# Moving the last modulation column sum and the last pieces' sums at two joints of a two-block kernel

## Chip, cores and metric

The kernel runs on one core of a Trainium2 chip. The metric is the device time of one execution in microseconds, the median over runs. Engines are named as in the profile: PE is TensorE, PEld its weight loads, DVE VectorE, ACT ScalarE, POOL GpSimd, SP SyncE.

## What is computed

Two transformer-like blocks follow each other on x of shape (1, 512, 1024), all in float32. Cut to what matters here:

```
first block:
  mod = silu(c) @ w_cond + b_cond         # six vectors of 1024: shift_m, scale_m, gate_m, shift_f, scale_f, gate_f
  h   = rmsnorm(x, g_mix_pre) * (1 + scale_m) + shift_m
  q, k, v, u = split(h @ w_in)            # 8 heads of stick-breaking attention, 4 pooling groups
  mix = concat(attention, pooling) @ w_out
  x   = x + gate_m * rmsnorm(mix, g_mix_post)
  h   = rmsnorm(x, g_ffn_pre) * (1 + scale_f) + shift_f
  f   = (silu(h @ w_gate) * (h @ w_up)) @ w_down          # hidden width 2816
  x   = x + gate_f * rmsnorm(f, g_ffn_post)
second block:
  x = x + hybrid_mixer(rmsnorm(x, norm_mix_w_2))          # chunked state-space scan, short convolution, gates
  x = x + swiglu(rmsnorm(x, norm_ffn_w_2))
  out = rmsnorm(x, final_norm_w_2)
```

## The kernel before

All activations are held with the channels on the partitions: a tensor of 1024 channels is eight tiles (k = 0 to 7) of 128 x 512 tokens. Every float32 product is made of three fast passes: a weight unit (128 output channels, up to 1024 input channels) is loaded by SyncE into one of four slots of raw; ScalarE rounds it into its high half whi (hi, line 1069); GpSimd subtracts for the low half wlo (lo, line 484); activations are split in the same way (h2h and h2l, h3h and h3l, mixh and mixl), and TensorE sums whi x high, whi x low and wlo x high in PSUM (unit, line 542; strip, line 560, does the same for one k and one half of the tokens, 256 columns). Units are numbered through the whole program: 16 to 23 are the output projection (U_OUT), 24 to 67 gate and up of the first block (U_GU1), 68 to 99 its down projection (U_DN1), 100 onwards the second block (U_SC).

Nothing schedules at run time: each engine has its instruction order written out by hand, in one function per engine, and semaphores hold the orders together (wait_ge, then_inc). An instruction that waits holds up everything behind it on its engine.

**Modulation.** VectorE multiplies w_cond row tiles by silu(c) and adds them up in macc (mod_unit, line 1602; unit n has m = n // 8 for the six vectors). mod_sum(m), line 592, lets TensorE sum macc over the partitions: eight float32 matmuls of one column, which run as 16 passes, into columns of PSUM bank PR[3]. mod_sum(5), for gate_f, stands in line 760 between out_first (first output unit, bank 0) and the units 17 to 19 of banks 1 to 3 (line 761 on). VectorE waits for it (msum_done 6), adds the bias to mod (line 1737), clears ssum (line 1755) and only then adds up squares; TensorE waits for mod ahead of unit 19, which overwrites bank 3.

**Output pieces.** Output tiles 0 to 3 come as whole pieces, tiles 4 to 7 as two half pieces each (PIECES_OUT, twelve pieces; piece 8 to 11 are the second half of tiles 4 to 7). For each, ScalarE squares it into sq and copies it to mix1 (keep, line 1251, out_piece, line 1256), and VectorE adds the square to ssum (add_piece, line 1745 on). The down projection has nine pieces; piece 8 is the second half of the last tile.

**The joints.** Between the output projection and gate/up (first joint, q = 0 and 1 for the two halves of the tokens), and between the down projection and the second block (second joint, q = 2 and 3), each half goes through this chain: TensorE sums ssum over the partitions (mix_sum, line 567); ScalarE makes rsqrt by ln and exp (mix_rms); VectorE's half_x (line 1583) does, for k = 0 to 7, a gate step into PSUM (line 1595) and one instruction later the residual step x = x + step (line 1590); ScalarE squares x into sqx (x_squares, line 1102); TensorE sums the squares (x_sum, line 572; in the first joint spread over the strips by SUMS_OUT, whose keys are (strip unit j, k) of the second half and whose values are the squares summed behind that strip); ScalarE makes the second rsqrt (x_rms); VectorE's half_h (line 1556) makes the full h (line 1566), ScalarE rounds it (split_half, line 1110), VectorE (GpSimd for k = 5 and 7) subtracts for the low half (line 1576 or 1578), and TensorE starts the next strips (line 782 on for h2, first_units, line 862, for h3). half_x and half_h take a function beside(k) that is called behind step k: by it other pieces are put between. The second halves of the last pieces, mixes 10 and 11 and down piece 8, must be squared and added before the mix_sum of the other half.

## Time and profile before

| | before |
|---|---|
| time, median of 3 runs | 1733.77 us (1731.59 to 1736.16) |
| profiled execution: time | 1734.22 us |
| profiled execution: span, first to last instruction | 1732.4 us |
| TensorE busy | 1692.5 us, 98% |
| VectorE / ScalarE / GpSimd busy | 734.0 / 707.8 / 785.0 us |
| mean granted clock of TensorE | 0.989 of full |
| DMA, mean over the span | 107 GB/s |

The granted clock is 1.00 at 2.4 GHz and 0.50 at 1.2 GHz. A timeline row gives the start and the duration in us, engine, line, operation, output and input tiles, their shape, and how many instructions are merged (x16); in brackets the idle time of the engine before it and what ended it. Successive instructions of an engine overlap a little in their records, so that pitches (start to start) are shorter than durations.

### The profile page before, as it was taken

The page shows a single profiled execution, that of the slowest core. Times are in us where ns is not written, and L with a number is a line of the kernel's source. Part 1 is how long each engine was busy: PE and PEld are TensorE (multiplying, and loading weights), DVE is VectorE, ACT ScalarE, POOL GpSimd, SP SyncE. Part 2 cuts the span into 40 slices and gives each one's busy share as a digit, 9 for nine tenths or more (in the row PEclk, how much of TensorE's full clock was granted, in tenths as well). Part 3 has the DMA queues.
Part 4 walks back from the last instruction along what each step waited for, and adds up shares of the span by engine and source line. Part 5 has one row for each costly group of instructions (what it writes and reads, how often), then busy time and mean ns, then how long its engine had stood idle before and what let it go on. Part 6 is the DMA issues. An engine that isn't in the chain of part 4 may idle for free.

```text
span 1732.4 us, 22044 instructions
## 1 busy us (share of the span) xinstructions
PE 1692.5 (98%) x8046; PEld 1377.0 (79%) x8046; DVE 734.0 (42%) x1120; ACT 707.8 (41%) x952; POOL 785.0 (45%) x612
## 2 busy tenths in 40 slices
PE   4999999999999999999999999999999999999998
PEld 3777698888888889888888888887888788888887
DVE  4576825111110026567768778676013222222002
ACT  2655536222223345433534545445223544333232
POOL 0533234444446653543434434445444444444763
PEclk8999999999999999999999999999999999999999
DMA  8544312322323323332332232322333222332332
GB/s 314 190 151 157 123 64 71 116 89 97 97 74 87 96 85 122 123 109 86 101 106 99 96 110 94 101 86 85 98 100 132 96 87 95 97 97 72 93 91 73
DMA packets 54132, 184.61 MB, mean 107 GB/s; under 512 B 5904, under 2 KB 8208, under 8 KB 53680
## 3 DMA queue, kind: packets, MB, share of 16 engines
q1 hardware_dynamic: 54064, 183.67, 32.2%
q8 instruction: 46, 0.75, 0.2%
q14 instruction: 22, 0.18, 0.0%
HBM read 179.39 MB, written 4.26 MB: 106 GB/s over the span
## 4 chain that ended last, share of the span: by engine, by line
PE 92%; DVE 4%; ACT 1%; DMA 1%; issue 1%; SPq 0%; DVEq 0%; ACTq 0%
PE PR L549 26%; PE PR L550 26%; PE PR L553 26%; PE PR L563 2%; PE PR L564 2%; PE PR L565 2%; PE AX L947 1%; DMA cond<-wcond 1%; DVE macc L1613 1%; PE AX L681 1%; PE AX L951 1%; PE AX L707 1%; PE AX L936 1%; PE AX L576 1%; PE AX L691 1%
## 5 line engine op out<-in xcount | busy, mean ns | idle before, releaser
L489 POOL TENSOR_TENSOR wlo<-raw,whi 128x512 fp32r<-128x512 f32 (+1 forms) x600 | 778.8, 1322 | 895.9 <-ACT whi L1075 895.9
L1075 ACT ACTIVATE whi<-raw 128x1024 fp32r<-128x1024 f32 x288 | 301.6, 1051 | 151.5 <-PE PR L553 132.4
L549 PE MATMUL PR<-h3h,whi 128*128 128x512 f32 x608 | 245.5, 404 | 0.0
L550 PE MATMUL PR<-h3l,whi 128*128 128x512 f32 x608 | 240.4, 395 | 0.0
L553 PE MATMUL PR<-h3h,wlo 128*128 128x512 f32 x608 | 154.1, 395 | 0.0
L549 PE MATMUL PR<-h4h,whi 128*128 128x512 f32 x351 | 139.4, 397 | 0.0
L550 PE MATMUL PR<-h4l,whi 128*128 128x512 f32 x351 | 138.6, 395 | 0.0
L553 PEld LDWEIGHTS PR<-h3h,wlo 128*128 128x128 f32 x608 | 114.2, 188 | 27.6
L549 PEld LDWEIGHTS PR<-h3h,whi 128*128 128x128 f32 x608 | 114.3, 188 | 26.7 <-issue 1.2
L550 PEld LDWEIGHTS PR<-h3l,whi 128*128 128x128 f32 x608 | 114.4, 188 | 26.4 <-issue 1.0
L549 PE MATMUL PR<-h2h,whi 128*128 128x512 f32 x320 | 126.7, 396 | 0.0
L550 PE MATMUL PR<-h2l,whi 128*128 128x512 f32 x320 | 126.4, 395 | 0.0
L549 PE MATMUL PR<-fh,whi 128*128 128x512 f32 x308 | 121.9, 396 | 0.0
L550 PE MATMUL PR<-fl,whi 128*128 128x512 f32 x308 | 121.7, 395 | 0.0
L1304 ACT ACTIVATE fh<-ff 128x512 f32 (+1 forms) x44 | 27.8, 632 | 197.0 <-DVE ff L1791 98.5
L1781 DVE TENSOR_TENSOR ff<-sg,PR 128x512 f32<-128x512 f32 x22 | 15.2, 689 | 182.3 <-PE PR L553 175.2
L553 PE MATMUL PR<-h4h,wlo 128*128 128x512 f32 x351 | 89.1, 396 | 0.0
L553 PE MATMUL PR<-h2h,wlo 128*128 128x512 f32 x320 | 81.2, 396 | 0.0
L553 PE MATMUL PR<-fh,wlo 128*128 128x512 f32 x308 | 81.0, 396 | 0.0
L549 PEld LDWEIGHTS PR<-h4h,whi 128*128 128x128 f32 x351 | 65.9, 188 | 16.4 <-issue 0.2
L550 PEld LDWEIGHTS PR<-h4l,whi 128*128 128x128 f32 x351 | 66.0, 188 | 15.9 <-issue 0.2
L553 PEld LDWEIGHTS PR<-h4h,wlo 128*128 128x128 f32 x351 | 65.9, 188 | 16.0
(328 smaller groups left out, 2981.7 us busy)
## 6 DMA issues: line engine op xcount, KB each, us to landing
raw<-w SPq DMA_DIRECT2D x224, 512.0 KB, 3.5
cond<-wcond SPq DMA_DIRECT2D x48, 512.0 KB, 4.6
raw<-w SPq DMA_DIRECT2D x32, 384.0 KB, 3.1
raw<-w SPq DMA_DIRECT2D x32, 320.0 KB, 2.9
abc_a<-acum_rows SPq DMA_DIRECT2D x8, 512.0 KB, 4.0
abc_b<-acum_rows SPq DMA_DIRECT2D x8, 512.0 KB, 4.4
x<-xin SPq DMA_DIRECT2D x1, 2048.0 KB, 10.3
x_keep<-x SPq DMA_DIRECT2D x1, 2048.0 KB, 7.3
```

The lines of the kernel that those rows point to most:

```text
L489: ins = pool.tensor_tensor(wlo[:, j, a:a + n], raw[:, j, a:a + n], whi[:, j, a:a + n], ALU.subtract)
L549: pe.matmul(bank, whi[:, j, w], oh[:, k0 + k, :], start=first and i == 0, stop=False)
L550: pe.matmul(bank, whi[:, j, w], ol[:, k0 + k, :], start=False, stop=False)
L553: mm = pe.matmul(bank, wlo[:, j, k * P:(k + 1) * P], oh[:, k0 + k, :], start=False, stop=last and i == n - 1)
L563: pe.matmul(bank[:, c], whi[:, j, w], oh[:, k0 + k, c], start=start, stop=False)
L564: pe.matmul(bank[:, c], whi[:, j, w], ol[:, k0 + k, c], start=False, stop=False)
L565: return pe.matmul(bank[:, c], wlo[:, j, w], oh[:, k0 + k, c], start=False, stop=stop)
L576: mm = pe.matmul(AX[:, 3, HALF[q % 2]], con_("ones"), sqx[:, k, :], start=k == 0, stop=k == KT - 1)
L681: mm = pe.matmul(AXf[:, c:c + T - j * P], ks[r, p % 2, j * P:(j + 1) * P], qs[r, p % 2, j * P:T], start=j != 3 and i == 0, stop=False, ski ...
L691: mm = pe.matmul(AXf[:, c:c + T - j * P], late[:, 2, :], part[:, c:c + T - j * P], start=False, stop=part is spl and j == NCH - 1, skip_gr ...
L1075: act.activation(whi[:, j, :], raw[:, j, :], ACT.Copy).then_inc(hi_ready, 1)
L1304: act.activation(tile(fh, 2 * i + b), ff[:, b, :], ACT.Copy).then_inc(fh_ready, 1)
```

## The change

- TensorE: mod_sum(5) moves from ahead of unit 17 to behind it, ahead of unit 18.
- SUMS_OUT: the sums over squares 3 to 7 of the first joint's first half move to earlier strips; the last from (3, 2) to (3, 0).
- ScalarE, first joint: squares 3 to 7 in one run, ahead of piece 10; piece 10 moves from between them to behind the split of h tile 0, behind the hi of unit 26 and x_rms(0).
- VectorE, first joint: the addition of piece 10 moves from behind half_x(0) to behind k = 0 of half_h(0).
- ScalarE, second joint: squares 5 to 7 in one run, ahead of down piece 8.
- VectorE, second joint: the addition of down piece 8 moves from behind k = 6 of half_x(2) to behind the whole of half_x(2).

No instruction is added or removed, and no DMA is moved.

```diff
--- before.py
+++ after.py
@@ -62,7 +62,7 @@
 
 
 OUT_K = (0, 1, 2, 4, 5, 6, 3, 7)
-SUMS_OUT = {(1, 7): (0, 1), (2, 2): (2,), (2, 5): (3,), (2, 7): (4,), (3, 0): (5,), (3, 1): (6,), (3, 2): (7,)}
+SUMS_OUT = {(1, 7): (0, 1), (2, 2): (2,), (2, 4): (3,), (2, 5): (4,), (2, 6): (5,), (2, 7): (6,), (3, 0): (7,)}
 SUMS_GU1 = {6: (0,), 7: (1, 2)}
 
 U_IN, U_OUT, U_GU1, U_DN1 = 0, 16, 24, 68
@@ -757,9 +757,9 @@
                 mm.then_inc(unit_used, 1)
 
             out_first()
-            mod_sum(5)
             for m in range(1, 4):
                 if m == 2:
+                    mod_sum(5)
                     pe.wait_ge(pooll_ready, 4)
                 if m == 3:
                     pe.wait_ge(mod_ready, 3)
@@ -1273,12 +1273,12 @@
             x_squares(0, (0, 1, 2))
             out_piece(9)
             hi(0, 4, U_GU1 + 1)
-            x_squares(0, (3, 4, 5))
-            out_piece(10)
-            x_squares(0, (6, 7))
+            x_squares(0, range(3, KT))
             hi(0, 4, U_GU1 + 2)
             x_rms(0)
-            split_half(0, h2h, (0, 1), shift1)
+            split_half(0, h2h, (0,), shift1)
+            out_piece(10)
+            split_half(0, h2h, (1,), shift1)
             out_piece(11)
             split_half(0, h2h, (2, 3), shift1)
             hi(0, 4, U_GU1 + 3)
@@ -1338,9 +1338,8 @@
             hi(0, 4, U_SC + 1)
             x_squares(2, (2, 3, 4))
             hi(0, 4, U_SC + 2)
-            x_squares(2, (5,))
+            x_squares(2, (5, 6, 7))
             down_piece(8)
-            x_squares(2, (6, 7))
             x_rms(2)
             mix_rms(3)
             split_half(2, h3h, (0, 1, 2))
@@ -1765,8 +1764,7 @@
             dve.wait_ge(mod_ready, 6)
             h_1 = (lambda k: affn[:, k:k + 1], lambda k: mod[:, 24 + k:25 + k], h2h, h2l)
             half_x(0, mix1, gmix, lambda k: out_piece({2: 8, 4: 9}[k]) if k in (2, 4) else None)
-            out_piece(10)
-            half_h(0, *h_1, lambda k: out_piece(11) if k == 1 else None)
+            half_h(0, *h_1, lambda k: out_piece(10 + k) if k < 2 else None)
             half_x(1, mix1, gmix)
             half_h(1, *h_1)
 
@@ -1813,7 +1811,8 @@
             down_piece(6)
             down_piece(7)
             h_2 = (lambda k: cols("norm_mix_w_2", k, 1), None, h3h, h3l)
-            half_x(2, mix2, gffn, lambda k: down_piece(8) if k == 6 else None)
+            half_x(2, mix2, gffn)
+            down_piece(8)
             half_h(2, *h_2)
             half_x(3, mix2, gffn)
             half_h(3, *h_2)
```

## Rows read from the trace of the kernel before

**Rows 1.** The page: busy time per engine, and two groups of its part 5

```profile
PE 1692.5 (98%) x8046; PEld 1377.0 (79%) x8046; DVE 734.0 (42%) x1120; ACT 707.8 (41%) x952; POOL 785.0 (45%) x612
...
L489 POOL TENSOR_TENSOR wlo<-raw,whi 128x512 fp32r<-128x512 f32 (+1 forms) x600 | 778.8, 1322 | 895.9 <-ACT whi L1075 895.9
L1075 ACT ACTIVATE whi<-raw 128x1024 fp32r<-128x1024 f32 x288 | 301.6, 1051 | 151.5 <-PE PR L553 132.4
```

**Rows 2.** Timeline, TensorE: start, us, line, tiles, shape, count, [idle before]

```profile
214.38 0.63 PE L756 MATMUL PR<-mixh,wlo 128*128 128x512 f32 x2
216.63 2.52 PE L598 MATMUL PR<-con,macc 128*128 128x1 f32 x16 [1.61 <-DVE macc L1613]
219.01 0.77 PE L549 MATMUL PR<-mixh,whi 128*128 128x512 f32 x1
...
227.24 0.40 PE L549 MATMUL PR<-mixh,whi 128*128 128x512 f32 x1
...
238.44 0.28 PE L563 MATMUL PR<-mixh,whi 128*128 128x256 f32 x1
...
249.79 0.28 PE L563 MATMUL PR<-mixh,whi 128*128 128x256 f32 x1
```

**Rows 3.** Stretches: us, busy (count) per engine, granted clock, DMA share, GB/s

```profile
28.00:50.00 22.00, 11.51 (x42) 10.29 (x43) 16.98 (x24) 8.04 (x11) 5.91 (x8) 0.50 0.78 274
119.00:127.00 8.00, 8.00 (x43) 5.68 (x43) 4.68 (x8) 6.28 (x10) 0.00 (x0) 1.00 0.78 260
...
216.60:219.00 2.40, 2.37 (x16) 2.38 (x17) 0.00 (x0) 0.00 (x0) 0.00 (x0) 0.75 0.58 203
219.00:224.00 5.00, 5.00 (x13) 3.94 (x14) 1.37 (x3) 2.03 (x3) 1.89 (x2) 0.50 0.00 0
225.00:238.00 13.00, 13.00 (x58) 10.46 (x57) 1.38 (x2) 4.06 (x6) 5.09 (x4) 1.00 0.26 82
```

**Rows 4.** Timeline of TensorE: an earlier modulation sum, in attention

```profile
122.05 1.84 PE L598 MATMUL PR<-con,macc 128*128 128x1 f32 x16
```

**Rows 5.** Timeline of VectorE around the last modulation sum

```profile
210.84 5.73 DVE L1613 SCALAR_TENSOR_TENSOR macc<-cond,cvec,macc 128x1024 f32<-128x1024 f32 x3
219.18 0.19 DVE L1737 TENSOR_TENSOR mod<-PR,vec 128x32 f32<-128x32 f32 x1 [2.61 <-PE PR L598]
```

**Rows 6.** Timeline of ScalarE: the first output piece

```profile
220.01 0.60 ACT L1253 ACTIVATE sq<-PR 128x512 f32<-128x512 f32 x1 [8.92 <-DVE ssum L1755]
```

**Rows 7.** Timeline of TensorE, first joint

```profile
262.81 0.59 PE L576 MATMUL AX<-sqx,con 128*128 128x256 f32 x2
...
266.08 0.39 PE L563 MATMUL PR<-h2h,whi 128*128 128x256 f32 x1 [0.90 <-DVE h2l L1578]
```

**Rows 8.** Timeline of VectorE, first joint

```profile
259.44 0.75 DVE L1590 TENSOR_TENSOR x<-x,AX 128x256 f32<-128x256 f32 x2
261.06 0.42 DVE L1750 TENSOR_TENSOR ssum<-ssum,sq 128x256 f32<-128x256 f32 x1 [0.87 <-ACT sq L1253]
```

**Rows 9.** Timeline of ScalarE, first joint

```profile
260.65 0.38 ACT L1253 ACTIVATE sq<-PR 128x256 f32<-128x256 f32 x1 [1.18 <-PE PR L565]
...
263.44 0.45 ACT L1090 ACTIVATE AX<-AX,vec 128x256 f32<-128x256 f32 x1 [0.58 <-PE AX L576]
```

**Rows 10.** Timeline of TensorE, second joint

```profile
641.84 2.75 PE L576 MATMUL AX<-sqx,con 128*128 128x256 f32 x12
645.33 1.13 PE L576 MATMUL AX<-sqx,con 128*128 128x256 f32 x4 [0.74 <-ACT sqx L1108]
...
649.03 0.36 PE L869 MATMUL AX<-h3h,wdt 128*128 128x256 f32 x1 [2.14 <-DVE h3l L1576]
...
659.54 3.62 PE L576 MATMUL AX<-sqx,con 128*128 128x256 f32 x16
```

**Rows 11.** Timeline of VectorE, second joint

```profile
643.12 0.98 DVE L1750 TENSOR_TENSOR ssum<-ssum,sq 128x256 f32<-128x256 f32 x1 [1.16 <-ACT sq L1253]
```

**Rows 12.** Timeline of ScalarE, second joint

```profile
642.73 0.36 ACT L1253 ACTIVATE sq<-PR 128x256 f32<-128x256 f32 x1
```

## The prediction

> **What bounds the kernel now.** I read the busy shares first: TensorE is busy for 1692.5 us of a span of 1732.4 [rows 1]. Nothing on another engine can matter unless TensorE waits for it. So the question for each of the three edits is how much TensorE time, idle or slow, stands at its place. Then I read TensorE's own timeline at the three places, and for each gap followed the named releaser back through the VectorE and ScalarE timelines. The brackets at the end of a timeline row give the idle time before it and what ended it.
>
> Place A is the step from the first to the second output unit. The low half of the first unit starts its last two matmuls at 214.38; the 16 one-column passes of the last modulation sum start only at 216.63, after 1.61 us idle on the macc product; the second unit starts at 219.01 and the third at 227.24 [rows 2]. The second unit thus lasts 8.23 us, the third and fourth (227.24 to the first strip at 238.44) 5.60 each: the 225.00 to 238.00 stretch is at a granted clock of 1.00, while 219.00 to 224.00 is at 0.50, the level of 1.2 GHz, and the fall lies in the stretch 216.60 to 219.00 with its mean of 0.75 [rows 3]. Before the fall the engine had idled for 1.6 us and then run one-column passes only. So A costs a wait and a clock fall.
>
> Place B is the first joint: TensorE idles 0.90 us before the first h2 strip at 266.08 [rows 7]. Place C, the second joint, idles 0.74 us in the middle of the eight square sums and 2.14 us before the first h3 strip [rows 10].
>
> **Part A, the modulation sum behind the second unit.** Nothing is removed or added; eight small matmuls (16 passes) move. I count from the place where the next unit could have started without them. The row at 214.38 holds two matmuls in 0.63 us, some 0.235 from one start to the next, so that is 214.85. To 227.24, the start of the third unit, the old order needs 12.39 us. The new order needs one unit at full clock, 5.60, and the sum at full clock. That has a row: the same 16 passes at 122.05 take 1.84 us, and so I take 1.84 [rows 4]: 12.39 - 5.60 - 1.84 = 4.95, less some 0.05 for the last pass's way out, **4.9 us**, of which 2.63 is the clock (8.23 - 5.60) and the rest the wait and what the sum itself loses at half clock.
>
> Is the macc product in time? Its last VectorE step is the third in the row at 210.84, over at 216.57 [rows 5]; the sum will be reached at 214.85 + 5.60 = 220.45, so 3.9 us late for it and no wait. Does the clock stay up? Around 122 the same sum stands between the pool map and the values of a head, and the stretch 119.00 to 127.00 has a clock of 1.00 [rows 3]. After the move the sum again stands between dense units, so I take full clock. The bounds: 2.63 us less if the clock falls all the same (the cost from this trace), nothing more to be won.
>
> The moved instruction also moves its readers. VectorE adds the bias to mod at 219.18, at once behind the last pass, then clears ssum; behind that wait are queued the sums of squares of the output pieces [rows 5]. In ScalarE's queue the first output piece waits for the cleared ssum and starts at 220.01 [rows 6]; behind it stand the high halves of units 20 to 23, behind those GpSimd's low halves and SyncE's loads of the next units. By the new order the sum ends near 222.3, and the first piece starts near 223.2, so 3.2 us later in time though TensorE is 4.9 earlier. Unit 20's halves: the piece's square and copy take some 1.0 us (0.60 each, a little overlapped [rows 6]), the high half 1.05, the low half two instructions of 1.32 [rows 1], so the unit is there at 223.2 + 1.0 + 1.05 + 2.64 = 227.9. TensorE wants it where the strips begin, 238.44 [rows 2] less 4.9, 233.5. So 5.6 us of slack cover this, and the chain gains on TensorE with every unit (2 us of ScalarE and 2.6 of GpSimd per unit of 5.6). If this cover were gone, each us of lateness would cost one. The fourth unit waits for mod (now near 222.5) and starts near 227.9: covered by 5.4. The loads behind are wanted more than 20 us later.
>
> **Part B, the first joint.** One strip is three 128x256 matmuls; 96 matmuls lie between 238.44 and 249.79 [rows 2], so 0.118 each, 0.355 a strip. The last square sum moves from behind strip (3,2) to behind (3,0), two strips earlier: 0.71 us. The sums keep their number, so TensorE's work is the same. Are the squares there? The last two residual steps start at 259.44 and take 0.75 [rows 8], so the last is there at 260.2. Now ScalarE has piece 10 ahead of it, which waits for TensorE until 260.65 [rows 9]; behind the change the square is there at 260.65. TensorE will reach the last sum at 262.81 - 0.71 = 262.10 [rows 7]: 1.4 us later, covered. The ln of x_rms follows the sum at once (263.44, released by it [rows 9]), so it comes 0.71 earlier.
>
> But piece 10 isn't free any more. Its VectorE addition stood at 261.06 in idle time [rows 8]; it takes 0.42 us, and now lies between the first and the second low half. ScalarE has its square and copy (0.38 for the square [rows 9], as much for the copy) between the first two splits. The first strip of h2 gains the full 0.71; what follows on VectorE is later by the addition. The next thing that TensorE waits for is the low halves behind the second rms of this joint, and then again the chain of residual steps of the second half, all queued behind. So the joint gains at least 0.71 - 0.42 = 0.29, if the addition counts in full, and 0.71 at most; consecutive VectorE instructions overlap a little, so I take **0.4 us**.
>
> **Part C, the second joint.** VectorE's half_x(2) stops at k = 6 for piece 8: 1.16 us idle, from 641.96 on, then the addition at 643.12, which takes 0.98, and only then the last gate step and two residual steps [rows 11]. ScalarE squares piece 8 at 642.73 only, when TensorE is done with the strips [rows 12]. TensorE has six sums from 641.84 (2.75 us), then waits for the last two squares, and runs them from 645.33 for 1.13, to 646.46 [rows 10]. Behind the change the remaining gate step and two residual steps follow at once (0.37 apiece, by the residual steps [rows 8]): the last x is there at 643.1, its square at 643.6. Eight sums in a row have a row of their own, 3.62 us from 659.54 [rows 10]. From 641.84 they end at 645.46 and reach the last square at 644.7, later than 643.6, so covered by 1.1 us. The gain at the sum is 646.46 - 645.46 = **1.0 us**.
>
> Piece 8 now comes behind the squares: ScalarE squares it near 643.6, VectorE adds it near 644.0 and, if it takes 0.98 again, is done at 645.0. The sum of the mix is reached on TensorE at 645.3. This cover is only 0.3 us thin, but what waits for it is the second rms, which ScalarE only starts behind the two steps of the first, so a little lateness costs nothing. The first strip of h3 (649.03) follows the first rms by way of full steps and split; it stands behind both and moves by 1.0. Bounds: 0.6 if piece 8 becomes the last thing, 1.0 otherwise.
>
> **Sum.** 4.9 + 0.4 + 1.0 = 6.3 us (bounds 2.3 + 0.3 + 0.6 = 3.2 and 4.9 + 0.7 + 1.0 = 6.6). The profiled execution took 1734.22 with a span of 1732.4, and 1.8 us around it that no edit touches. 1734.22 - 6.3 = 1727.9, say **1728.0 us**. The median of the runs shown, 1733.77, is 0.45 below the profiled execution, and the runs spread from 1731.59 to 1736.16. Behind the second joint TensorE has no other wait up to the end that is tied to something which stays put: what is won here isn't given back, unless a DMA or a semaphore that I took as moving along doesn't.
>
> A page of the Trainium skill speaks against the certainty of the clock term. In this trace the engine fell to 0.50 in the middle of the modulation sum and rose after 224.00 [rows 3]. The page "TensorE: Matmul & The Clock Gate", Part 1: The HAM clock gate, says that the clock has just two levels, that idleness lowers it and sustained work raises it, and that the point where it switches differs from run to run. With that rule some executions of the kernel before might pay less than 2.63 us here.
>
> **Rivals.**
> (1) The clock isn't won: either it falls behind the moved sum as well, or the usual execution of before doesn't have the fall. For it: only one profiled execution shows the fall, and one-column passes keep the array nearly empty in either place. Against it: the sum at 122.05 stands in full clock [rows 3, 4]. Time: 1728.0 + 2.6 = 1730.6. Chance 0.13.
> (2) The joints give nothing: the wait moves to the next releaser (piece 10 in the split chain; piece 8's addition with its 0.98 us). For it: in both joints the piece was in idle time and now lies in the chain. Against it: the slack worked out above. Time: 1728.0 + 1.4 = 1729.4. Chance 0.13.
> (3) Slower than before: the clock falls at the moved sum and doesn't come back soon. In the opening it stays at 0.50 for the whole stretch 28.00 to 50.00 [rows 3], with TensorE half idle. Were it as long here, in dense work, 22 us at half clock do 11 us of work, so 1728.0 + 11 = 1739.0. It decides from 12.6 us at half clock on (6.3 lost). Against it: here it came back within 7 us of dense work. Chance 0.04.
> The forecast has the remaining 0.70, its own range being 1725.7 to 1730.3 (half the spread of the runs, 2.3 us, either side).
>
> **How the numbers follow.** About 0.3%, 5.2 us, is what a measurement can tell from no change, so faster means under 1728.6. The forecast lies only 0.6 us beyond that line, and the spread of the runs is larger: of its 0.70 I put 0.52 on faster and 0.18 on same. Rival 1 gives 0.02 faster and 0.11 same, rival 2 0.04 and 0.09, rival 3 0.04 slower. Sums: faster 0.58, same 0.38, slower 0.04. The range runs from 1725.3 (6.6 won, less 2.3 of spread) to 1731.9, which takes in rival 1 with half of its spread.
>
> **What the new profile would show.** A right: no idle before the modulation sum, 16 passes in 1.8 to 1.9 us near 220.4, the third unit's start near 222.3, clock 1.00 from 215 to 240. B right: piece 10's addition between the first two low halves, the wait before the first h2 strip near 0.2 us in place of 0.90. C right: x_sum in one block of 16 passes in 3.6 us without a wait, the 2.14 us wait before h3 as long as before. The prediction is wrong if the clock shows 0.50 anywhere between 215 and 300, if the strips at 233.5 wait for a low half, or if TensorE waits for a square in either joint.

## The result and the profile after

The changed kernel takes 1729.15 us (median of 17 runs, 1727.78 to 1731.9), the kernel before beside it 1734.82 (17 runs): a ratio of 0.9973, 95% interval 0.9966 to 0.9979. By the ratio that is 4.7 us less, 3.6 to 5.9 by the interval. The two medians lie 5.7 us apart; one of the 17 runs of the kernel before took 8909.14 us, and without it its median is 1734.3 and the distance 5.1. The forecast was 1728.0 us and 6.3 us less; the range, 1725.3 to 1731.9, holds the time. By the prediction's bound of 0.3% the gain of 0.27% counts as "same", to which it had given 0.38, against 0.58 for "faster"; the interval lies on both sides of that bound. The profiled execution took 1728.74 us, with this span and these busy shares (page of the changed kernel):

```profile
span 1726.9 us, 22044 instructions
...
PE 1689.9 (98%) x8046; PEld 1375.3 (80%) x8046; DVE 736.3 (43%) x1120; ACT 708.9 (41%) x952; POOL 786.3 (46%) x612
```

The span is 5.5 us shorter than before. The two traces give it by stretches, since a stretch of TensorE's timeline between two marks that both kernels have can be compared to 0.05 us. The marks are starts of TensorE instructions: the last pool map, the last matmul group of the pooling ahead of the output projection (208.29 before, 208.69 after), the first 256-column strip of the output projection (238.44 [rows 2], 233.82), the first h2 strip (266.08 [rows 7], 261.23), the first of the eight square sums of the second joint (641.84, 637.30), the first h3 instruction (649.03 [rows 10], 643.49), and the last square sum of the program (1725.06, 1719.56).

| stretch, us | before | after | gain |
|---|---|---|---|
| start of the span to the last pool map | 208.29 | 208.69 | -0.40 |
| pool map to first output strip (part A) | 30.15 | 25.13 | 5.02 |
| first output strip to first h2 strip (part B) | 27.64 | 27.41 | 0.23 |
| first h2 strip to second joint's sums (part B's tail) | 375.76 | 376.07 | -0.31 |
| second joint's sums to first h3 (part C) | 7.19 | 6.19 | 1.00 |
| first h3 to last square sum | 1076.03 | 1076.07 | -0.04 |

So A and C came as forecast, and B is a loss of 0.08 us where 0.4 was forecast.

**Part A.** Timeline of TensorE, changed kernel: the 16 passes without idle ahead of them, the third unit behind them, the first strip. It answers to rows 2.

```profile
220.85 1.84 PE L598 MATMUL PR<-con,macc 128*128 128x1 f32 x16
222.55 0.47 PE L549 MATMUL PR<-mixh,whi 128*128 128x512 f32 x1
...
233.82 0.28 PE L563 MATMUL PR<-mixh,whi 128*128 128x256 f32 x1
```

The stretches of it that answer to rows 3 (us; busy time and count of PE, PEld, DVE, ACT and POOL; granted clock; DMA share; GB/s):

```profile
215.00:216.60 1.60, 1.60 (x8) 1.31 (x7) 1.60 (x1) 0.00 (x0) 0.90 (x1) 1.00 0.00 0
...
219.00:224.00 5.00, 5.00 (x31) 4.40 (x30) 0.68 (x2) 0.45 (x1) 0.00 (x0) 1.00 0.00 0
225.00:238.00 13.00, 13.00 (x75) 11.27 (x74) 4.30 (x7) 7.24 (x12) 10.32 (x9) 1.00 0.39 122
```

The passes take 1.84 us in place of 2.52. The third unit starts at 222.55, 13.86 us behind the last pool map, where it started 18.95 behind it (227.24 [rows 2] less 208.29). The clock is 1.00 in all three stretches, where it was 0.50 from 219 to 224 [rows 3]. The readers of the sum are later, as reckoned: mod and the first output piece, on VectorE and ScalarE (they answer to rows 5 and 6):

```profile
222.73 0.19 DVE L1736 TENSOR_TENSOR mod<-PR,vec 128x32 f32<-128x32 f32 x1 [5.75 <-PE PR L598]
```

```profile
223.56 0.60 ACT L1253 ACTIVATE sq<-PR 128x512 f32<-128x512 f32 x1 [12.06 <-DVE ssum L1754]
```

The first piece starts at 223.56 (forecast 223.2), and nothing on TensorE waits for it.

**Part B.** TensorE, ScalarE and VectorE of the changed kernel in the first joint (rows 7 to 9):

```profile
257.51 0.59 PE L576 MATMUL AX<-sqx,con 128*128 128x256 f32 x2
...
261.23 0.38 PE L563 MATMUL PR<-h2h,whi 128*128 128x256 f32 x1 [0.64 <-DVE h2l L1577]
```

```profile
258.14 0.45 ACT L1090 ACTIVATE AX<-AX,vec 128x256 f32<-128x256 f32 x1 [0.16 <-PE AX L576]
```

```profile
259.02 0.87 DVE L1565 SCALAR_TENSOR_TENSOR hth<-x,affn,AX 128x256 f32<-128x256 f32 x2 [3.43 <-ACT AX L1092]
260.08 1.09 DVE L1577 SCALAR_TENSOR_TENSOR h2l<-hth,mod,h2h 128x256 fp32r<-128x256 f32 x1 [0.19 <-ACT h2h L1122]
261.10 0.41 DVE L1749 TENSOR_TENSOR ssum<-ssum,sq 128x256 f32<-128x256 f32 x1
261.43 0.47 DVE L1565 SCALAR_TENSOR_TENSOR hth<-x,affn,AX 128x256 f32<-128x256 f32 x1
```

ScalarE's high half of unit 26, in the changed kernel and in the kernel before:

```profile
256.93 1.06 ACT L1075 ACTIVATE whi<-raw 128x1024 fp32r<-128x1024 f32 x1 [0.88 <-PE PR L565]
```

```profile
261.80 1.06 ACT L1075 ACTIVATE whi<-raw 128x1024 fp32r<-128x1024 f32 x1
```

The last square sum is at 257.51: 23.69 us behind the first output strip, where it was 24.37 [rows 2, 7], 0.68 earlier. The ln of x_rms (258.14) and the full steps (259.02) are earlier by as much. Then the first low half, at 260.08, takes 1.09 us, and piece 10's addition follows it at 261.10. The first h2 strip still waits 0.64 us, where it waited 0.90. GpSimd's timeline shows what VectorE ran beside; first GpSimd in the changed kernel, then VectorE and GpSimd in the kernel before:

```profile
258.06 2.83 POOL L489 TENSOR_TENSOR wlo<-raw,whi 128x256 fp32r<-128x256 f32 x4 [1.85 <-ACT whi L1075]
```

```profile
265.38 0.65 DVE L1578 SCALAR_TENSOR_TENSOR h2l<-hth,mod,h2h 128x256 fp32r<-128x256 f32 x1 [0.18 <-ACT h2h L1122]
265.95 0.47 DVE L1566 SCALAR_TENSOR_TENSOR hth<-x,affn,AX 128x256 f32<-128x256 f32 x1
```

```profile
262.94 2.81 POOL L489 TENSOR_TENSOR wlo<-raw,whi 128x256 fp32r<-128x256 f32 x4 [2.13 <-ACT whi L1075]
```

GpSimd makes the low half of unit 26 until 260.89 here and until 265.75 before, 27.07 and 27.31 us behind the first output strip, so only 0.24 earlier. Before, the first low half of h2 took 0.65 us (265.38), its successors 0.47; it was done 0.28 after GpSimd. Here it is again done 0.28 after GpSimd.

GpSimd can only start behind the high half, and this moved little: 23.11 us behind the first output strip in place of 23.36. Before, it stood in ScalarE's queue behind piece 10 and two squares. Now those are out of its way, but it waits 0.88 us for TensorE to end the strips of unit 22, whose slot it takes. That end is itself later: it released piece 10 at 260.65 [rows 9], 22.21 behind the first output strip, and now releases the high half at 23.11, since the new SUMS_OUT puts two more square sums ahead of it.

**Part C.** TensorE and VectorE of the changed kernel in the second joint (rows 10 and 11):

```profile
637.30 3.62 PE L576 MATMUL AX<-sqx,con 128*128 128x256 f32 x16
640.76 0.59 PE L570 MATMUL AX<-ssum,con 128*128 128x256 f32 x2
643.49 0.35 PE L869 MATMUL AX<-h3h,wdt 128*128 128x256 f32 x1 [2.13 <-DVE h3l L1575]
```

```profile
637.87 0.75 DVE L1589 TENSOR_TENSOR x<-x,AX 128x256 f32<-128x256 f32 x2
639.37 0.92 DVE L1749 TENSOR_TENSOR ssum<-ssum,sq 128x256 f32<-128x256 f32 x1 [0.75 <-ACT sq L1253]
```

The eight sums are one block of 3.62 us, the last two residual steps come ahead of piece 8's addition, which takes 0.92 and ends 0.47 us before the sum of the mix wants it at 640.76. The 2.14 us of idle ahead of h3 are 2.1 still.

### The profile page after: what moved, and what is told of

Same layout as the page of the kernel before. It is cut to its first block, busy times and chain, and to the rows that moved or that the text cites. A ratio compares the mean times of both kernels' runs of the same rounds, so it can differ in the third digit from the quotient of the medians.

```text
span 1726.9 us, 22044 instructions
## 1 busy us (share of the span) xinstructions
PE 1689.9 (98%) x8046; PEld 1375.3 (80%) x8046; DVE 736.3 (43%) x1120; ACT 708.9 (41%) x952; POOL 786.3 (46%) x612
## 4 chain that ended last, share of the span: by engine, by line
PE 93%; DVE 3%; DMA 1%; ACT 1%; issue 1%; SPq 0%; DVEq 0%; ACTq 0%
PE PR L549 26%; PE PR L553 26%; PE PR L550 26%; PE PR L563 2%; PE PR L564 2%; PE PR L565 2%; PE AX L947 1%; DMA cond<-wcond 1%; DVE macc L1612 1%; PE AX L681 1%; PE AX L951 1%; PE AX L576 1%; PE AX L707 1%; PE AX L936 1%; PE AX L691 1%
```

## The experiments

All are compared by the same marks. The stretches of all kernels, with the time that TensorE had a granted clock of 0.50 at place A and around the first h3 instruction:

| kernel | A stretch | strips to h2 | h2 to sums | sums to h3 | h3 to end | us at 0.50: A, C |
|---|---|---|---|---|---|---|
| before | 30.15 | 27.64 | 375.76 | 7.19 | 1076.03 | 6.8, 0 |
| after | 25.13 | 27.41 | 376.07 | 6.19 | 1076.07 | 0, 0 |
| A alone | 25.14 | 27.66 | 375.75 | 7.20 | 1077.56 | 0, 3.4 |
| B alone | 30.18 | 27.39 | 376.08 | 7.21 | 1077.58 | 6.8, 3.4 |
| C alone | 30.14 | 27.65 | 375.75 | 6.18 | 1077.61 | 6.8, 3.4 |
| A and C | 25.13 | 27.66 | 375.74 | 6.19 | 1077.59 | 0, 3.4 |
| quarter of a low half | 25.13 | 26.80 | 376.08 | 6.19 | 1077.57 | 0, 3.4 |
| piece 10 in idle time | 25.12 | 27.58 | 375.75 | 6.19 | 1077.55 | 0, 3.4 |
| sum in its old place, no long idle | 25.96 | 27.65 | 375.76 | 7.20 | 1077.58 | 0, 3.4 |
| sum behind the third unit | 27.11 | 27.40 | 376.06 | 6.18 | 1077.51 | 3.4, 3.4 |
| passes doubled | 28.46 | 27.39 | 376.06 | 6.19 | 1076.04 | 3.4, 0 |
| idle alone | 27.02 | 27.41 | 376.07 | 6.18 | 1076.05 | 0, 0 |
| three additions | 25.13 | 27.16 | 375.77 | 6.18 | 1076.05 | 0, 0 |
| the same, opening filled | 25.12 | 27.17 | 375.75 | 6.19 | 1076.04 | 0, 0 |

### The parts one by one

**A alone**

```diff
             out_first()
-            mod_sum(5)
             for m in range(1, 4):
                 if m == 2:
+                    mod_sum(5)
                     pe.wait_ge(pooll_ready, 4)
```

> The kernel before with part A alone: the modulation column sum behind the second output unit. My theory: all of the gain from the pool map's start to the first strip of the output projection is A's, so this stretch takes 25.1 us (30.15 before, 25.13 with the whole change), with clock 1.00 in it, and the joints are as before: 27.6 us from the first output strip to the first h2 strip, 7.2 us from the second joint's first square sum to the first h3 strip. Time 5.0 us less than before in total, give or take the opening. Rival (clock not won in the usual run): the profile again shows 0.50 for some us behind the sum, the stretch takes 27.7, and the timed ratio is no better than 0.9986.

Measured: ratio 0.9970 (0.9959 to 0.9981), 1730.25 us; the stretch 25.14, the joints as before. A is most of the change's gain, and the timed ratio lies below the 0.9986 that the rival allowed. The rival that the clock isn't won falls: in none of the profiles with the new order does it fall at this place, and in all three with the old order (before, B alone, C alone) it does, 6.8 us long and with stretches of 30.14 to 30.18.

One thing wasn't expected. Behind the first h3 instruction the clock fell in this profile, in a place that part A doesn't touch (stretches of A alone, columns as in rows 3):

```profile
648.00:650.00 2.00, 2.00 (x11) 2.00 (x11) 1.72 (x5) 1.01 (x3) 1.95 (x3) 0.50 0.00 0
```

**B alone**

```diff
-SUMS_OUT = {(1, 7): (0, 1), (2, 2): (2,), (2, 5): (3,), (2, 7): (4,), (3, 0): (5,), (3, 1): (6,), (3, 2): (7,)}
+SUMS_OUT = {(1, 7): (0, 1), (2, 2): (2,), (2, 4): (3,), (2, 5): (4,), (2, 6): (5,), (2, 7): (6,), (3, 0): (7,)}
...
-            x_squares(0, (3, 4, 5))
-            out_piece(10)
-            x_squares(0, (6, 7))
+            x_squares(0, range(3, KT))
             hi(0, 4, U_GU1 + 2)
             x_rms(0)
-            split_half(0, h2h, (0, 1), shift1)
+            split_half(0, h2h, (0,), shift1)
+            out_piece(10)
+            split_half(0, h2h, (1,), shift1)
...
-            out_piece(10)
-            half_h(0, *h_1, lambda k: out_piece(11) if k == 1 else None)
+            half_h(0, *h_1, lambda k: out_piece(10 + k) if k < 2 else None)
```

> The kernel before with part B alone: squares 3 to 7 ahead of piece 10, its addition between the first two low halves, the sums over squares moved to earlier strips. By the forecast the joint gains 0.4 us. By the theory that I have from the two traces it gains nothing: x_rms comes 0.7 us earlier, but the first low half of h2 on VectorE is held until GpSimd is done with the low half of unit 26, which comes only 0.2 us earlier, and the addition of piece 10 (0.33) lies behind it in the chain. From the first output strip to the first h2 strip 27.4 us (27.64 before), from there to the second joint's first square sum 376.1 (375.76 before): in sum 0.1 us slower. The duration of the first h2l subtraction near 1.1 us where the kernel before has 0.65. Time: ratio 1.000.

Measured: 27.39 and 376.08, so 0.25 won and 0.32 lost, 0.07 us slower in the trace. The timed ratio is 0.9990 (0.9981 to 0.9999), which the trace doesn't explain: the stretches say no gain, while the interval ends just short of 1. So the trace carries the reading that B brings nothing, and the 0.1% stays open.

**C alone**

```diff
-            x_squares(2, (5,))
+            x_squares(2, (5, 6, 7))
             down_piece(8)
-            x_squares(2, (6, 7))
...
-            half_x(2, mix2, gffn, lambda k: down_piece(8) if k == 6 else None)
+            half_x(2, mix2, gffn)
+            down_piece(8)
```

> The kernel before with part C alone: the second joint's squares 5 to 7 ahead of down piece 8, its addition behind the residual steps. My theory: x_sum runs as one block of 3.6 us, the stretch from its start to the first h3 strip takes 6.2 us in place of 7.19, everything else as before: 1.0 us less, ratio 0.9994. Rival (piece 8's addition becomes the last thing): the stretch takes 6.6 or more, with the idle before the h3 strip longer than 2.1 us.

Measured: 6.18 us in place of 7.19, ratio 0.9989 (0.9977 to 1.0000). The 1.0 us stands, piece 8's addition isn't the last thing.

**A and C without B.** The two diffs together.

> The changed kernel without part B (parts A and C alone). By the forecast's term B it is 0.4 us slower than the changed kernel; by the theory from the two traces it is as fast or 0.1 us faster: pool map to strips 25.1 us, strips to h2 27.6, h2 to the second joint's sum 375.8, that sum to h3 6.2. Ratio to before 0.9965, against 0.9973 (0.9966 to 0.9979) of the whole change.

Measured: ratio 0.9961 (0.9947 to 0.9974), 1728.76 us. The stretches are those of A alone and C alone, and 0.07 us shorter than the changed kernel's in the first joint. B brings nothing as it stands, by the traces; the interval of this run and that of the whole change (0.9966 to 0.9979) overlap.

### What holds the first joint

**A quarter of GpSimd's low half.** One unit's low half is left unfinished, and so its product is off.

```diff
-            for u in range(U_GU1 - 1, U_GU1 + 3):
+            for u in range(U_GU1 - 1, U_GU1 + 2):
                 lo(0, u, parts=4)
+            pool.wait_ge(hi_ready, U_GU1 + 3)
+            pool.tensor_tensor(wlo[:, 2, 0:256], raw[:, 2, 0:256], whi[:, 2, 0:256], ALU.subtract).then_inc(lo_ready, 1)
```

> The changed kernel, but GpSimd makes only the first quarter of the low half of unit 26 (256 of 1024 columns; the other three quarters of that unit's low half are left as they were, so the values of this unit are off). It frees GpSimd some 2.1 us earlier, before VectorE comes to the first low half of h2. If that subtraction is held by GpSimd (theory), it takes 0.5 us in place of 1.09, and the stretch from the first output strip to the first h2 strip falls from 27.41 to 26.9 or less, most of the 0.7 us by which x_rms came earlier. If it waits for something else, it stays at 1.1 us and the stretch at 27.4.

VectorE's first low half, then GpSimd's only quarter:

```profile
260.07 0.48 DVE L1579 SCALAR_TENSOR_TENSOR h2l<-hth,mod,h2h 128x256 fp32r<-128x256 f32 x1 [0.19 <-ACT h2h L1124]
```

```profile
258.04 0.74 POOL L509 TENSOR_TENSOR wlo<-raw,whi 128x256 fp32r<-128x256 f32 x1 [1.83 <-ACT whi L1077]
```

0.48 us in place of 1.09, and the first h2 strip comes 26.80 us behind the first output strip: 0.61 earlier than in the changed kernel. What held the first low half was GpSimd's work on unit 26. With it away B would bring 0.84 - 0.32 = 0.52 us (27.64 - 26.80, less the tail).

**Piece 10 in idle time**

```diff
             x_squares(0, range(3, KT))
             hi(0, 4, U_GU1 + 2)
+            out_piece(10)
             x_rms(0)
-            split_half(0, h2h, (0,), shift1)
-            out_piece(10)
-            split_half(0, h2h, (1,), shift1)
+            split_half(0, h2h, (0, 1), shift1)
...
-            half_h(0, *h_1, lambda k: out_piece(10 + k) if k < 2 else None)
+            out_piece(10)
+            half_h(0, *h_1, lambda k: out_piece(11) if k == 1 else None)
```

> The changed kernel, but with piece 10 put back into idle time: on ScalarE ahead of x_rms(0) behind the high half of unit 26, on VectorE ahead of half_h(0), while the squares stay ahead of it. x_rms(0) comes some 0.4 us later than in the changed kernel. If the first low half of h2 is held by GpSimd anyway (theory), the first h2 strip doesn't move (27.4 us from the first output strip), and the chain behind is shorter by the addition: 375.75 from there to the second joint's sum in place of 376.07, so 0.3 us faster than the changed kernel. By the rival (the rms leads, GpSimd plays no part) the first h2 strip comes 0.4 us later (27.8) and the two cancel.

VectorE's addition and first low half, then GpSimd:

```profile
257.28 0.80 DVE L1748 TENSOR_TENSOR ssum<-ssum,sq 128x256 f32<-128x256 f32 x1 [2.69 <-ACT sq L1253]
...
259.35 0.99 DVE L1576 SCALAR_TENSOR_TENSOR h2l<-hth,mod,h2h 128x256 fp32r<-128x256 f32 x1 [0.18 <-ACT h2h L1122]
```

```profile
257.05 3.00 POOL L489 TENSOR_TENSOR wlo<-raw,whi 128x256 fp32r<-128x256 f32 x4 [1.85 <-ACT whi L1075]
```

The tail is 375.75, the 0.32 us of the addition are back: they were the loss in the chain. But the first h2 strip came 0.17 later than in the changed kernel (27.58). The addition met GpSimd and took 0.80 us, and GpSimd took 3.00 where it had 2.83: each holds up the other. In sum 0.15 us better than the changed kernel, half of what was expected; timed 0.9977 (0.9968 to 0.9986), not to be told from it.

### What lowers the clock at place A

**The sum in its old place without the long idle.** The last product step of macc covers 8 of 1024 columns, so most of that row tile is missing from gate_f.

```diff
-            for n in range(45, 48):
+            for n in range(45, 47):
                 mod_unit(n)
+            j, uses = cond_at(47)
+            dve.wait_ge(cond_in[j], 16 * uses)
+            dve.wait_ge(*cond_taken(46))
+            dve.scalar_tensor_tensor(macc[:, 1, 0:8], cond[:, j, 0:8], cvec[:, 7:8], macc[:, 1, 0:8],
+                                     ALU.mult, ALU.add).then_inc(cond_used, 1)
```

> The kernel before with the modulation sum in its old place, but the last product step on macc (row tile 47) covers only 8 of 1024 columns, so macc is complete when TensorE arrives; this leaves most of that row tile out of gate_f. It takes the 1.6 us of idle away and leaves the 16 one-column passes between dense units. If idle and passes together lower the clock (theory), there is no fall: passes in 1.84 us, second unit in 5.6, pool map to first strip 25.1 us. If the one-column passes alone lower it at this place, the clock shows 0.50 behind them and the stretch takes 27.7 or more.

TensorE, then VectorE's 8-column step:

```profile
216.22 1.95 PE L598 MATMUL PR<-con,macc 128*128 128x1 f32 x16 [0.56 <-DVE macc L1738]
218.03 0.47 PE L549 MATMUL PR<-mixh,whi 128*128 128x512 f32 x1
```

```profile
215.11 1.05 DVE L1738 SCALAR_TENSOR_TENSOR macc<-cond,cvec,macc 128x8 f32<-128x8 f32 x1
```

The idle didn't go to zero, since that step of 8 columns took 1.05 us: GpSimd was at unit 19's low half. But with 0.56 us of idle in place of 1.61 the clock stayed, and the passes took 1.95. The stretch is 0.83 longer than with the sum moved, 0.56 of it this idle.

**The sum behind the third unit**

```diff
                 if m == 2:
-                    mod_sum(5)
                     pe.wait_ge(pooll_ready, 4)
                 if m == 3:
+                    mod_sum(5)
                     pe.wait_ge(mod_ready, 3)
```

> The changed kernel with the modulation sum one unit further back, behind the third output unit. It tests the cover that the prediction reckoned with: 5.4 us between mod and the fourth unit, 5.6 between unit 20's low half and the first strip. Both should be used up by 5.6 us more: TensorE idles some 0.3 to 0.6 us ahead of the fourth unit, waiting for mod on VectorE, and at most some tenths for a low half at the first strips. Pool map to first strip 25.4 to 25.9 us. If the cover were much larger than I worked out, 25.1 without a wait; if smaller (ScalarE's queue behind the first piece), more than 26.5.

TensorE, and its granted clock by stretches:

```profile
226.04 1.84 PE L598 MATMUL PR<-con,macc 128*128 128x1 f32 x16
228.16 0.52 PE L549 MATMUL PR<-mixh,whi 128*128 128x512 f32 x1 [0.28 <-DVE mod L1736]
```

```profile
226.00:228.00 2.00, 1.88 (x17) 1.75 (x15) 0.08 (x1) 0.00 (x0) 0.00 (x0) 1.00 0.00 0
228.50:231.00 2.50, 2.50 (x7) 1.96 (x6) 0.84 (x2) 2.26 (x4) 0.15 (x1) 0.50 0.00 0
232.00:235.00 3.00, 3.00 (x15) 2.42 (x14) 1.85 (x2) 2.61 (x4) 3.00 (x3) 1.00 0.05 8
```

The cover is as worked out: 0.28 us of idle for mod, none for a low half. But the stretch is 27.11, not 25.4 to 25.9: behind 16 passes and 0.28 us of idle the clock fell for 3.4 us. So a long idle isn't needed. The changed kernel's place for the sum has no wait next to it.

**The passes doubled, no idle**

```diff
-                for k in range(KT):
+                for k in list(range(KT)) * (2 if m == 5 else 1):
                     mm = pe.matmul(PR[:, 3, KT * m + k:KT * m + k + 1], macc[:, m % 2, k * P:(k + 1) * P],
```

> The changed kernel with the one-column passes of the last modulation sum run twice over (32 passes, the same values), still with no idle ahead of them. It parts idle from one-column passes as the cause of the clock fall. If the passes count as next to no work (theory, after the sum behind the third unit fell with only 0.3 us of idle), the clock falls to 0.50 and the stretch from the pool map to the first strip takes 25.13 + 1.8 + 1.5 to 2.7 = 28.4 to 29.6 us. If a fall needs real idle, it takes 26.9 us at clock 1.00.

Stretches of this kernel (columns as in rows 3):

```profile
221.90:225.50 3.60, 3.60 (x34) 3.59 (x33) 0.00 (x0) 0.00 (x0) 0.00 (x0) 1.00 0.00 0
225.50:229.00 3.50, 3.50 (x11) 2.79 (x11) 1.42 (x4) 2.60 (x5) 0.49 (x1) 0.60 0.02 5
229.60:233.00 3.40, 3.40 (x16) 2.77 (x15) 0.75 (x1) 0.94 (x2) 3.40 (x4) 1.00 0.15 14
```

TensorE is busy for all of 221.90 to 225.50 by the profile, with 32 one-column passes, and the clock falls behind them all the same. 28.46 us, as the theory has it.

**The idle alone**

```diff
             out_first()
+            pe.wait_ge(*cond_taken(47))
             for m in range(1, 4):
```

> The changed kernel, with TensorE made to wait for the finished macc at the old place too, while the passes stay behind the second unit. It has the idle of the kernel before (1.6 to 1.9 us), without the passes next to it. Theory: idle of this length alone doesn't lower the clock; the stretch takes 25.13 + 1.9 = 27.0 us, clock 1.00. If idle alone lowers it, 28.5 to 29.7 with 0.50 in the second unit.

TensorE's first instruction behind the wait, then the stretches:

```profile
217.46 0.50 PE L549 MATMUL PR<-mixh,whi 128*128 128x512 f32 x1 [1.62 <-DVE macc L1613]
```

```profile
215.00:217.40 2.40, 0.84 (x4) 0.35 (x2) 2.29 (x2) 0.00 (x0) 1.32 (x1) 1.00 0.09 14
217.40:223.00 5.60, 5.54 (x24) 4.49 (x25) 0.00 (x1) 0.00 (x0) 0.00 (x0) 1.00 0.26 88
```

1.62 us of idle, as long as before, and no fall in this profile; the stretch is 27.02. So of A's 5.02 us the wait itself is 1.9 (this kernel against the changed one), and 3.1 are the clock, in the second unit (2.6) and in the passes. In the kernel before, the idle and the passes stood side by side, and there the clock fell.

**The same passes in attention.** Each kernel has three earlier modulation sums of the same 16 passes, near 122 [rows 4], 162 and 191 us, in code that no edit touches. Behind the first the clock fell in 3 of the 14 profiles (A alone, passes doubled, opening filled), behind the third in 7 (B alone, A and C, quarter of a low half, piece 10 in idle time, sum in its old place, idle alone, three additions), behind the second in none. The profiles of the kernels before and after, of C alone and of the sum behind the third unit have no such fall. TensorE of A and C at the third sum, then its stretches, then the same matmuls in the kernel before:

```profile
190.09 1.95 PE L598 MATMUL PR<-con,macc 128*128 128x1 f32 x16
191.96 4.06 PE L707 MATMUL AX<-pw,vtok 128*64 128x512 f32 x8
```

```profile
188.40:192.40 4.00, 4.00 (x29) 3.33 (x28) 3.83 (x5) 0.29 (x1) 0.00 (x0) 1.00 0.78 266
192.50:195.90 3.40, 3.40 (x8) 1.30 (x6) 1.91 (x7) 1.55 (x2) 0.00 (x0) 0.50 1.02 417
```

```profile
192.55 2.37 PE L707 MATMUL AX<-pw,vtok 128*64 128x512 f32 x8
```

TensorE is busy for 4.00 of 4.00 us ahead of the fall, and the matmuls behind the sum then take 4.06 us in place of 2.37. So 16 passes in work without a gap can also be followed by a fall, and the same code has it in some profiles and not in others. One profile without a fall, as for the idle alone and for the sum in its old place, therefore doesn't show that the place never has one.

### A version with what was learnt

**Three additions to the changed kernel:** piece 10 in idle time as above, the high half of unit 26 in two instructions with GpSimd starting behind the first, and matmuls without use while TensorE waits for h3.

```diff
-            for u in range(U_GU1 - 1, U_GU1 + 3):
+            for u in range(U_GU1 - 1, U_GU1 + 2):
                 lo(0, u, parts=4)
+            for a in range(0, 1024, 256):
+                if a == 0:
+                    pool.wait_ge(hi_half, 1)
...
             mix_sum(3, V_DN1 + N_DN)
+            pe.wait_ge(hi_ready, U_SC + 1)
+            for _ in range(8):
+                pe.matmul(PR[:, 0, :], whi[:, 0, 0:P], whi[:, 0, 0:T], start=True, stop=True)
...
+            act.activation(whi[:, 2, 0:512], raw[:, 2, 0:512], ACT.Copy).then_inc(hi_half, 1)
+            act.activation(whi[:, 2, 512:1024], raw[:, 2, 512:1024], ACT.Copy).then_inc(hi_ready, 1)
```

> The changed kernel with three additions that the runs point to. Piece 10 in idle time (as in the run before). ScalarE makes the high half of unit 26 in two halves, so that GpSimd starts on it 0.5 us earlier: the first low half of h2 is set free earlier, first output strip to first h2 strip 27.1 us (27.58 without it), then 375.75. And eight idle-time matmuls into a free bank behind the second joint's last sum of ssum, while TensorE waits for h3: if low activity there is what lowers the clock in 8 of 10 profiles, it stays at 1.00, and the 3.3 us at 0.50 (1.5 us of time) don't appear; the last output strips' sum then follows the first h3 strip after 1076.1 us in place of 1077.6. In all 0.5 us and mostly 1.5 us less than the changed kernel: 1727.2, ratio to before 0.996.

VectorE in the first joint of this kernel: piece 10's addition and the first low half.

```profile
257.40 0.96 DVE L1762 TENSOR_TENSOR ssum<-ssum,sq 128x256 f32<-128x256 f32 x1 [2.77 <-ACT sq L1264]
...
259.47 0.48 DVE L1590 SCALAR_TENSOR_TENSOR h2l<-hth,mod,h2h 128x256 fp32r<-128x256 f32 x1 [0.19 <-ACT h2h L1133]
```

The first low half is free (0.48 us), 27.16 and 375.77: the first joint gains 0.47 us on before, where the changed kernel lost 0.08. Time 1727.89 us, ratio 0.9965 (0.9952 to 0.9979), better than the kernel before and by the traces 0.55 us better than the changed one; timed, the two can't be told apart. Whether the filler at the second joint did anything stays open: the clock didn't fall there, but it also didn't in the two kernels of the same chip without a filler (passes doubled, idle alone) nor in the kernels before and after, while it had in the eight kernels on two other chips.

**The same with a filled opening**

```diff
             mod_first(0)
+            for _ in range(7):
+                pe.matmul(AX[:, 2, :], con_("ones"), con[:, 0:T], start=True, stop=True)
             mod_first(1)
```

> The kernel of the run before, with seven more idle-time matmuls (float32, 512 columns, on constants into a free bank) in the opening, while TensorE waits 9 to 10 us for the second product of the modulation. In all profiles the clock is at 0.50 from 27 to about 51 us. Theory: it rises during the filler, so the second sum of the opening takes 1.9 us in place of 3.57 and the first pair of units some 0.6 less; the last pool map starts 2 to 3 us earlier (208.3 before, 207.7 to 210.6 in all profiles), ratio to before 0.9945. Rival: the filler overruns and delays the sum by as much as it gains.

TensorE in the opening of this kernel: the filler's seven matmuls (14 passes), the second sum, the first pair of units.

```profile
31.43 8.94 PE L658 MATMUL AX<-con 128*128 128x512 f32 x14
40.58 1.95 PE L614 MATMUL PR<-con,macc 128*128 128x1 f32 x16 [0.21 <-DVE macc L1627]
43.84 5.44 PE L633 MATMUL PR<-h1h,whi 128*128 128x512 f32 x16 [1.31 <-DVE h1h L1564]
```

The filler brings the clock up before the second sum, which takes 1.95 us in place of 3.58, and TensorE starts on the first pair of units 3.26 us behind that sum's start, not 5.07. Of the 1.8 us only 0.8 is left at the last pool map (167.4 us behind that sum in place of 168.2): TensorE waits 1.0 us there for the pooled tile. The clock fell once in attention in both profiles, here behind the sum near 120 us and without the filler behind the third one, so neither 0.8 nor 1.8 is a clean price of the filler. 1726.78 us, ratio 0.9959 (0.9945 to 0.9973): the fastest median, less than the 2 to 3 us expected, and not clear of the run without it. It is a version that beats the kernel before; that it beats the changed one rests on the traces.

## Why the prediction came out as it did

- **What bounds it, and place A.** Right in mechanism and size in these profiles: 5.02 us against 4.9. The macc product was in time, the passes took 1.84, the clock stayed up. The cover worked out for mod and unit 20 (5.4 and 5.6 us) was real: with the sum 5.6 us later still, 0.28 us of waiting came up. What the prediction told of the fall (idle, then passes) was a description. At this place the clock fell with both side by side (three profiles), with 16 passes and 0.28 us of idle behind them (one) and with 32 passes and no idle (one). It didn't fall with 16 passes between dense units (eight profiles), with 1.62 us of idle alone (one) or with 0.56 us of idle ahead of the passes (one), so how much idle it takes stays open.
- **The reason given for full clock.** It was weaker than it looked. The prediction leaned on the sum at 122.05 in full clock [rows 3, 4]; behind that same sum the clock fell in 3 of the 14 profiles, and the profile at hand happened to be one of the others. That the new place keeps its clock rests on its own eight profiles, not on that comparison.
- **Whether the fall differs from run to run.** At place A it didn't: the old order fell in all three profiles, for 6.8 us each, so no profiled execution is seen to have paid less than the 2.63 us. Elsewhere it does: in attention as above, and at the second joint, where the clock fell in 8 of the 12 kernels that had no filler there. And engine time that the profile calls busy doesn't protect: TensorE was busy for 3.60 of 3.60 us ahead of the fall behind the doubled passes, and for 4.00 of 4.00 ahead of the one near 192. The Trainium skill's page "TensorE: Matmul & The Clock Gate", Part 1: The HAM clock gate, has idleness lower the clock, at a point that differs from run to run. The trace agrees at the second joint, where 2.1 us of idle stand ahead of h3, and falls in attention differ from profile to profile; but ahead of those and of the doubled passes' fall the profile shows no idle, and there the measurement decides.
- **Part B.** Wrong, and this is the step: "The first strip of h2 gains the full 0.71". The sum and x_rms did come earlier (0.68), but the strip only by 0.23, since the first low half of h2 ends when GpSimd is done with unit 26, and GpSimd's start hangs on ScalarE's high half, which now waits for TensorE's end of the strips of unit 22 (slot 2). That chain moved by 0.24 only, and the moved square sums, two of them ahead of that end, are part of why. The rows were there before: 0.65 us for an instruction whose successors take 0.47, with GpSimd at work until 0.28 us before its end. I had followed the releaser that the bracket names and had not laid GpSimd's timeline beside the instruction's own duration; a held instruction counts as busy, not as waiting. The lower bound, 0.29, was therefore no bound. The second term, the addition of piece 10 in the chain (0.42, taken as 0.3), was right: 0.31.
- **The hold between the engines.** In every case met here the held VectorE instruction has two operands in SBUF: the low half (1.09 in place of 0.48), piece 10's addition (0.80), the macc step of 8 columns (1.05). The full steps, which read one operand from PSUM, ran at 0.87 for two beside a busy GpSimd. By the Trainium skill's page "SBUF — State Buffer", Who interferes with whom, a VectorE instruction with two SBUF inputs contends with a GpSimd instruction that reads SBUF, and the order of issue decides who is blocked. That the two hold each other up agrees with these rows, both ways round: GpSimd's 3.00 us in place of 2.83 beside piece 10's addition is the other direction. Which of them goes first these rows don't settle: in the changed kernel the low half's row starts at 260.08 and that of GpSimd's last quarter at 260.16, and the low half still ended 0.28 us behind it.
- **Signs.** Those of A and C came. Of B's, the addition between the two low halves came, the wait of 0.2 us ahead of the first h2 strip didn't: it was 0.64. None of the signs named for being wrong (0.50 between 215 and 300, a low half awaited at 233.5, a square awaited) would have caught that.
- **Part C.** Right in mechanism and size: 1.00, without a wait for a square, with 0.47 us of cover for the mix (0.3 was reckoned).
- **The sum and the chances.** By the traces 5.02 - 0.08 + 1.00 = 5.9 us against 6.3; the span's 5.5 has 0.40 less because the opening was later in this execution. Timed it is 4.7 with an interval up to 5.9. The forecast stood 0.6 us beyond the bound of 0.3%; the 0.5 us that part B didn't bring take nearly all of that, and the rest lies between the traces and the timed ratio. Three things that scatter the profiles are now seen: the last pool map starts anywhere from 207.7 to 210.6 us in the 14 profiles, the fall at the second joint costs 1.5 us where it happens (1077.5 to 1077.6 in place of 1076.0 to 1076.1), and one behind the sum near 122 some 0.9 (the last pool map 169.0 us behind the second sum of the opening for A alone, 168.0 and 168.1 in the two kernels compared). Why the ratio gives less than the traces add up to is not settled; its interval just reaches their 5.9 us.
- **Rivals.** (1), clock not won, falls. (2), joints give nothing, was half right: the first joint's gain is gone, but piece 10 in the split chain, which it named, took 0.31 of it, and GpSimd's hold, which it didn't, 0.45 (0.68 less 0.23); the second joint kept all of its 1.0. (3), a lasting fall, didn't come.

## What to carry to other kernels

Where a short run of matmuls with very few columns stands next to a wait, move it between dense work: here the wait was 1.9 us of the gain and the granted clock 3.1. Look at more than one profile before trusting that a place keeps its clock: the same 16 passes in attention kept it in some profiles and lost it in others. Before crediting an earlier releaser with its whole lead, compare the duration of each instruction in the chain with that of its like elsewhere: one that is longer than its neighbours is held by another engine, and the lead ends there. And a piece of work in idle time costs nothing until the idle around it is taken away; put it back into idle time, not into the chain.

## What the hardware showed that was not expected

- A VectorE instruction over 8 columns took 1.05 us (215.11) beside a busy GpSimd; such a hold has nothing to do with the instruction's own size. It works both ways: GpSimd's four quarters took 3.00 us in place of 2.83 when VectorE's addition fell among them.
- TensorE lost its clock while busy without a gap, behind 32 one-column passes, and behind 16 of them in attention in 10 of 14 profiles (once in each, 3.4 us at 0.50); at place A it lost it behind 16 of them with 0.28 us of idle.
- The clock fell around 2.1 us of idle at the second joint in all eight kernels of two chips and in none of the four of a third, though two of those four had the same code there; nor did it in the kernels before and after. Each such fall is 3.4 us at 0.50 and costs 1.5 us of time. What sets it apart wasn't found.
